# Output projection: tokens stationary and 512 channels streamed, in place of channels stationary and tokens streamed

## The chip, the cores and the metric

The kernel runs on one core of a Trainium2 chip. The metric is the time of one execution on the device in microseconds. All inputs and outputs are float32.

## What is computed

One layer of a decoder over 1,024 prompt tokens and 64 sample tokens (8 sequences of 8), with 2,048 channels. A modulated RMSNorm and one input projection feed two attention branches, `o_a` (512 wide) and `o_b` (1,024 wide). What matters here is the end:

```python
def branch_out(o_a, o_b, z_a, z_b, g_a, g_b, w_pa, w_pb, w_out):
    u_a = (o_a * silu(z_a)) @ w_pa
    u_b = (o_b * silu(z_b)) @ w_pb
    return (sigmoid(g_a) * u_a + sigmoid(g_b) * u_b) @ w_out

mod = silu(c) @ w_ada + b_ada          # shift, scale, gate = split(mod, 3)
x = x + gate * branch_out(...)         # gate: one row for the prompt, one per sample sequence
y = rmsnorm(x, g_final)
```

## The kernel before

Large products are computed as three. A float32 operand is split into a high part (ScalarE casts it to the matmul's reduced type) and a low part (VectorE subtracts the high part from the original), and PE adds high x high, low x high and high x low.

The stages before the last one (input projection, scores and top-k, attention of the prompt, then the eight sample sequences) are not touched. The last stage, from 2508 us on, works on three chunks of tokens (`COLS`): 384, 384 and 320 columns, where the last chunk holds 256 prompt and the 64 sample tokens. Channels lie on partitions, tokens in columns. For each chunk there are two loops of 16 steps.

- **Merge step c** (`merge_step`, PE's `merge`): 4 blocks of w_pa and 8 of w_pb (128x128, for 128 output channels) are stationary, the gated branch outputs `o_hi`, `o_lo` stream through: 36 matmuls. VectorE's `merge` (L1646, L1647, L1649) multiplies both results by their gate tiles and adds them into `m_raw`; ScalarE's `upper` and VectorE's `lower` split this into `m_hi` and `m_lo`. The last two merges of a chunk are combined in the first two steps of its projection.
- **Projection step c** (`out_step`, `project`): 16 blocks of w_out (for 128 output channels) are stationary, `m_hi` and `m_lo` stream: 48 matmuls into one bank. VectorE multiplies by the gate, a number for each partition (`gated`, L1663, L1666), PE turns the 128-channel result into token rows with three transposes (`turn`, L1795), VectorE adds them to the rows of x in `y_row` (`add_rows`, L1675, L1679), and ScalarE squares and sums them (`squares`, L1590). The transposes of step c come behind the matmuls of step c + 1, those of step 15 in the first merge step of the next chunk.

Weights for both loops pass through the same buffers: four of `u_raw` (1,024 KB each when full), loaded by SP in one fixed order; two of `u_hi`, cast by ScalarE (L1577), and two of `u_lo`, subtracted by VectorE (L1637). A cast into a `u_hi` buffer waits until PE is through with the step before the last (`prod_done`), a load into `u_raw` until the subtraction four steps earlier is done (`u_lo_set`).

The gate tiles of merge c (two, 192 KB each, 160 KB in the last chunk) are loaded into `gates`, which has four buffers. In `sp_merge` the order within a step is: the weights of merge c, a wait until merge c - 4 is combined, the gates of merge c:

```python
need(sp, m_set, mi - 3)
for x in range(2):
    sp.dma_start(gates[:, u, x, 0:n], scr["proj"][...][:, a:b]).then_inc(gate_landed[u], 16)
```

After the 16 merge steps SP issues the load of the chunk's rows of x into `y_row` (3,072 KB, in the last chunk 2,048 KB and 512 KB), in chunk 0 also 1,024 KB of the final norm's weights (`g_row`), and then the w_out blocks. Behind the fourth w_out block it loads the next chunk's branch outputs (`load_oz`). The finished rows of a chunk are scaled by VectorE in merge steps 4 to 6 of the next (`normal`) and stored from GpSimd's queue. At the end, the last chunk's rows are normalized with the work shared by ScalarE and VectorE and stored in six pieces.

Of the kernel before, what the change touches and what calls it, by code (L numbers as in the profile page):

```python
# [127 lines left out]
def decode_step(nc, ins, outs, scr):  # L128
    ctx = ExitStack()
    with ctx:  # L130
# [1277 lines left out]
        r_col = at("r_col", [P, 2, CW], F32, A0 + 36864)  # L1408
        sq_out = at("sq_out", [P, 3, P], F32, A0 + 52224)
        sq_sum = at("sq_sum", [P, KT, 3], F32, A0 + 47744)  # L1410
# [5 lines left out]
        gates = at("gates", [P, 4, 2, CW], F32, A0 + 143872)  # L1416
# [11 lines left out]
        gate_landed = [sem(f"gate_landed{i}") for i in range(4)]  # L1428
# [5 lines left out]
        y_out = sem("y_out")  # L1434
        r_turned = sem("r_turned")
        r_added = sem("r_added")
        r_squared = sem("r_squared")
        x_row_landed = sem("x_row_landed")
# [7 lines left out]
        y_last = sem("y_last")  # L1446
        TURN_AT = 11
        GAINED = 12 * P
# [5 lines left out]
        def quads(eng, body, alone):  # L1454


            i = 0
            while i < 4:
                j = i + 1
                if i not in alone:  # L1460
                    while j < 4 and j not in alone:
                        j += 1
                if j == i + 1:
                    for u in range(4):
                        body(4 * i + u, u, i)
# [4 lines left out]
                i = j  # L1470

# [21 lines left out]
        def sp_merge(sp):  # L1493
            sp.wait_ge(so_done, NB - 1)
            sp.wait_ge(prep_set, 6 * NB)
            for ch, (a, b) in enumerate(COLS):
                n = b - a

                def load_merge(c, u, q):
# [5 lines left out]
                    need(sp, m_set, mi - 3)  # L1505
                    for x in range(2):
                        sp.dma_start(gates[:, u, x, 0:n], scr["proj"][bass.ds(c + (T_G + x * KT), 1)][0][:, a:b])\
                            .then_inc(gate_landed[u], 16)

                def load_out(c, u, q):  # L1510
                    cols, s = bass.ds(c * P, P), c + (2 * KT * ch + KT)
                    sp.wait_ge(u_lo_set, s - 3)
                    for k0 in (0, KT // 2):
                        sp.dma_start(u_raw[:, u, k0:k0 + KT // 2, :],
                                     w_out[k0 * P:(k0 + KT // 2) * P, cols].rearrange("(k p) n -> p k n", p=P))\
                            .then_inc(u_landed[u], 16)
                    if isinstance(c, int) and c == 3 and ch + 1 < NCH:
                        load_oz(sp, ch + 1)

                quads(sp, load_merge, (0,))  # L1520
                sp.wait_ge(prod_done, 1)
                need(sp, y_stored, 16 * 3 * ch)
                whole = NP[ch] // P
                sp.dma_start(y_row[:, 0:whole, :], ins["x_prompt"][0, a:a + NP[ch], :].rearrange("(t p) n -> p t n", p=P))\
                    .then_inc(x_row_landed, 16)
                if whole < 3:
                    sp.dma_start(y_row[0:SMP, 2, :], x_tiles[QT][0]).then_inc(x_row_landed, 16)
# [4 lines left out]
                quads(sp, load_out, (0,))  # L1532
            done = TT - 3
            half = GAINED // 2
            for x in range(2):
                sp.wait_ge(y_norm, done + x + 1)
                sp.dma_start(y_tiles[TT - 3][0][:, x * half:(x + 1) * half], y_row[:, 0, x * half:(x + 1) * half])\
                    .then_inc(y_last, 16)
            sp.wait_ge(y_scaled, 1)
            sp.dma_start(y_tiles[TT - 2][0][:, 0:GAINED], y_row[:, 1, 0:GAINED]).then_inc(y_last, 16)  # L1540
            for j in range(2):
                sp.wait_ge(y_norm, done + j + 3)
                sp.dma_start(y_tiles[TT - 3 + j][0][:, GAINED:D], y_row[:, j, GAINED:D]).then_inc(y_last, 16)
            sp.wait_ge(y_scaled, 2)
            sp.wait_ge(y_norm, done + 5)
            sp.dma_start(y_tiles[TT - 1][0], y_row[0:SMP, 2, :]).then_inc(y_last, 16)
            sp.wait_ge(y_last, 16 * 6)
# [23 lines left out]
        def act_merge(act):  # L1571
# [11 lines left out]
            def squares(ch, c):  # L1583
                act.wait_ge(r_added, c + (KT * ch + 1))
                if isinstance(c, int) and c == 0 and ch:
                    act.wait_ge(y_ssum, ch)
                need(act, r_squared, c + KT * ch)
                for j, t in enumerate(TILES[ch]):
                    rows = ROWS_OF(t)
                    last = nc.scalar.activation(sq_out[0:rows, j, :], y_row[0:rows, j, bass.ds(c * P, P)], ACT.Square,  # L1590
                                                accum_out=sq_sum[0:rows, bass.ds(c, 1), j])
                last.then_inc(r_squared, 1)
# [6 lines left out]
            for ch in range(NCH):  # L1599
                def merge_step(c, u, q):  # L1600
# [4 lines left out]
                    if not isinstance(c, int) or c >= 2:  # L1605
                        upper(ch, c - 2)
                    if isinstance(c, int) and ch:
                        if c <= 2:
                            squares(ch - 1, KT - 3 + c)
# [3 lines left out]
                def out_step(c, u, q):  # L1613
                    split(c + (2 * KT * ch + KT), u, q + (8 * ch + 4), KT)
                    if isinstance(c, int) and c < 2:
                        upper(ch, KT - 2 + c)
                    if not isinstance(c, int) or c >= 3:
                        squares(ch, c - 3)
                    if isinstance(c, int) and 12 <= c < 15 and ch + 1 < NCH:
# [3 lines left out]
                quads(act, out_step, (0, 3))  # L1623
            for c in range(KT - 3, KT):
                squares(NCH - 1, c)
            root(NCH - 1)
            act.wait_ge(y_rstd, NCH)
            act.wait_ge(y_gained, 6)
            for j in (1, 2):
                t = TILES[NCH - 1][j]  # L1630
                part = y_row[0:ROWS_OF(t), j, 0:GAINED]
                nc.scalar.activation(part, part, ACT.Copy, scale=rstd[0:ROWS_OF(t), t:t + 1]).then_inc(y_scaled, 1)

        def dve_merge(dve):
# [5 lines left out]
            def merge(ch, c, u, q):  # L1640

                n, mi = WN[ch], c + KT * ch
                dve.wait_ge(gate_landed[u], q * 32 + 32)
                dve.wait_ge(prod_done, c + (2 * KT * ch + 1))
                ga, gb = gates[:, u, 0, 0:n], gates[:, u, 1, 0:n]
# [6 lines left out]
            def lower(ch, c):  # L1652
                dve.wait_ge(m_hi_set, c + (KT * ch + 1))
                at_c = (slice(None), bass.ds(c, 1), slice(0, WN[ch]))
                nc.vector.tensor_tensor(m_lo[at_c], m_raw[at_c], m_hi[at_c], ALU.subtract).then_inc(m_lo_set, 1)

            def gated(ch, c, par):
                n, np_, oi = WN[ch], NP[ch], c + KT * ch
                dve.wait_ge(prod_done, c + (2 * KT * ch + KT + 1))
                need(dve, r_turned, oi - 1)  # L1660
                gate = mod_t[:, bass.ds(c + 2 * KT, 1), :].rearrange("p o n -> p (o n)")
                if np_ < n:
                    nc.vector.tensor_tensor(r_col[:, par, np_:n].rearrange("p (b t) -> p b t", b=NB),  # L1663
                                            banks[:, 4 + par, np_:n].rearrange("p (b t) -> p b t", b=NB),
                                            gate[:, 0:NB, None].to_broadcast([P, NB, NT]), ALU.mult)
                nc.vector.tensor_scalar(r_col[:, par, 0:np_], banks[:, 4 + par, 0:np_], gate[:, 8:9], None, ALU.mult)\  # L1666
                    .then_inc(y_out, 1)

            def add_rows(ch, c, par):
                dve.wait_ge(r_turned, c + (KT * ch + 1))  # L1670
                if isinstance(c, int) and c == 0:
                    dve.wait_ge(x_row_landed, 16 * (ch + 1) + 16 * (ch == NCH - 1))
                whole = NP[ch] // P
                dst = y_row[:, 0:whole, bass.ds(c * P, P)]
                last = nc.vector.tensor_tensor(dst, banks[:, 6 + par, 0:whole * P].rearrange("p (t n) -> p t n", n=P),  # L1675
                                               dst, ALU.add)
                if whole < 3:
                    dst = y_row[0:SMP, 2, bass.ds(c * P, P)]
                    last = nc.vector.tensor_tensor(dst, banks[0:SMP, 6 + par, 2 * P:3 * P], dst, ALU.add)  # L1679
                last.then_inc(r_added, 1)  # L1680

            def sum_rows(ch):
                dve.wait_ge(r_squared, KT * (ch + 1))
                nc.vector.tensor_reduce(ssum[:, 3 * ch:3 * ch + 3], sq_sum[:].rearrange("p c t -> p t c"), AX, ALU.add)\
                    .then_inc(y_ssum, 1)
# [16 lines left out]
            def gained(j, c0, c1):  # L1702
                rows = ROWS_OF(TILES[NCH - 1][j])
                dve.wait_ge(small_in, 128)
                dve.wait_ge(r_squared, KT * (NCH - 1) + c1)
                part = y_row[0:rows, j, c0 * P:c1 * P]
                nc.vector.tensor_tensor(part, part, g_row[c0 // 8][0:rows, c0 % 8 * P:(c1 - c0 // 8 * 8) * P], ALU.mult)\
# [727 lines left out]
```

## Time and profile before

| | |
|---|---|
| median of 3 runs | 3211.28 us (3210.11 to 3213.46) |
| the profiled execution, first to last instruction | 3203.8 us |
| mean granted clock of PE | 0.993 of full speed |
| PE busy | 3119.2 us, 97% |
| VectorE, ScalarE, GpSimd busy | 1702.1, 768.7 and 276.4 us |
| last stage (merges and projections) | 2508.4 to 3203.8 us |

The profile is of one execution and counts from its first to its last instruction; the runs' times also hold what lies around that, 7.5 us by the median. PE is matrix multiplication, PEld its weight load, which runs beside it, DVE is VectorE, ACT is ScalarE, POOL is GpSimd, SPq is the DMA queue that SyncE feeds. Matmuls overlap, so a matmul's own duration in the views is longer than the distance between the starts of two. KB are 1,024 bytes.

### The profile page before, as it was taken

What the parts mean: (1) busy time and instruction counts of PE and PEld (TensorE: products, weight loads), DVE (VectorE), ACT (ScalarE), POOL (GpSimd) and SP (SyncE); (2) the same over time, 40 slices, a digit from 0 to 9 for tenths busy, and PEclk for the clock granted to TensorE, in tenths of its full rate; (3) what the DMA queues carried; (4) which work ended last, traced back from release to release, by engine and by line L of the source; (5) the groups of instructions that cost most, each with busy time, mean ns of one, the idle gap of its engine ahead of it and who ended that gap; (6) DMA issues with size and microseconds to landing.
All of it is one profiled execution on the core that took longest, in us unless ns stands there. A gap on an engine that the chain in (4) does not pass through costs nothing. (4 is left out here: it accounts for less than half of the span.)

```text
span 3203.8 us, 52657 instructions
## 1 busy us (share of the span) xinstructions
PE 3119.2 (97%) x20776; PEld 2986.7 (93%) x20787; DVE 1702.1 (53%) x2398; ACT 768.7 (24%) x1252; POOL 276.4 (9%) x460
## 2 busy tenths in 40 slices
PE   5989999999999999999999999999999999999998
PEld 4869999999999999999999999878877899999998
DVE  4578888411333354555455555556654654654654
ACT  5240000011000111211111111354433333333333
POOL 3100000000000000000000000133224110010000
PEclk8999999999999999999999999999999999999999
DMA  9832222222222222332332332751259894584673
GB/s 350 278 119 68 73 74 68 72 68 72 60 80 60 81 73 88 94 99 87 86 111 82 86 96 84 245 145 49 81 161 311 238 281 132 187 260 120 204 215 92
DMA packets 522687, 419.32 MB, mean 131 GB/s; under 512 B 19915, under 2 KB 491211, under 8 KB 519563
## 3 DMA queue, kind: packets, MB, share of 16 engines
q1 hardware_dynamic: 500532, 339.48, 37.1%
q0 software_dynamic: 22048, 78.45, 6.6%
q8 instruction: 64, 1.05, 0.1%
q14 instruction: 43, 0.35, 0.0%
HBM read 345.28 MB, written 74.68 MB: 131 GB/s over the span
## 5 line engine op out<-in xcount | busy, mean ns | idle before, releaser
L292 PE MATMUL banks<-h_hi,w_hi 128*128 128x352 f32 (+1 forms) x3552 | 1162.5, 327 | 0.0
L294 PE MATMUL banks<-h_hi,w_lo 128*128 128x352 f32 (+1 forms) x3552 | 1158.3, 326 | 0.0
L293 PE MATMUL banks<-h_lo,w_hi 128*128 128x352 f32 (+1 forms) x3552 | 1157.4, 326 | 0.0
L292 PEld LDWEIGHTS banks<-h_hi,w_hi 128*128 128x128 f32 x3552 | 666.9, 188 | 3.1 <-issue 3.0
L293 PEld LDWEIGHTS banks<-h_lo,w_hi 128*128 128x128 f32 x3552 | 669.2, 188 | 0.0
L294 PEld LDWEIGHTS banks<-h_hi,w_lo 128*128 128x128 f32 x3552 | 666.2, 188 | 0.0
L283 DVE TENSOR_TENSOR w_lo<-w_raw,w_hi 128x2048 fp32r<-128x2048 f32 x77 | 175.4, 2278 | 644.7 <-ACT w_hi L278 521.1
L371 ACT ACTIVATE col<-banks 128x384 f32<-128x384 f32 x150 | 71.2, 475 | 1024.0 <-PE banks L294 984.4
L1846 DVE MAX8 best<-work 128x8 f32<-128x1088 f32 x224 | 289.4, 1292 | 10.0
L1848 DVE MATCH_REPLACE8 work<-best,work 128x1088 f32<-128x1088 f32 x224 | 285.9, 1277 | 0.5 <-issue 0.3
L278 ACT CAST w_hi<-w_raw 128x2048 fp32r<-128x2048 f32 x77 | 146.1, 1897 | 570.4 <-PE banks L294 520.3
L1782 PE MATMUL banks<-m_hi,u_hi 128*128 128x384 f32 (+1 forms) x768 | 254.1, 331 | 0.8 <-DVE u_lo L1637 0.8
L1784 PE MATMUL banks<-m_hi,u_lo 128*128 128x384 f32 (+1 forms) x768 | 250.5, 326 | 0.0
L1783 PE MATMUL banks<-m_lo,u_hi 128*128 128x384 f32 (+1 forms) x768 | 250.2, 326 | 0.0
L1577 ACT CAST u_hi<-u_raw 128x1536 fp32r<-128x1536 f32 (+1 forms) x96 | 162.9, 1696 | 283.7 <-PE banks L1784 269.1
L1637 DVE TENSOR_TENSOR u_lo<-u_raw,u_hi 128x1536 fp32r<-128x1536 f32 (+1 forms) x96 | 194.9, 2031 | 62.0 <-ACT u_hi L1577 61.7
L2016 POOL DMA_DIRECT2D scratch_proj<-col x76 | 40.4, 531 | 1738.1 <-ACT col L371 1125.6
L1782 PE MATMUL banks<-o_hi,u_hi 128*128 128x384 f32 (+1 forms) x576 | 188.3, 327 | 1.0 <-DVE u_lo L1637 1.0
L1784 PE MATMUL banks<-o_hi,u_lo 128*128 128x384 f32 (+1 forms) x576 | 187.6, 326 | 0.0
L1783 PE MATMUL banks<-o_lo,u_hi 128*128 128x384 f32 (+1 forms) x576 | 187.6, 326 | 0.0
L386 DVE TENSOR_TENSOR rot_b<-banks,rot_sin 64x384 f32<-64x384 f32 (+1 forms) x156 | 83.1, 533 | 193.4 <-PE banks L294 188.9
L1782 PEld LDWEIGHTS banks<-m_hi,u_hi 128*128 128x128 f32 x768 | 144.2, 188 | 1.4 <-DVE u_lo L1637 1.4
(275 smaller groups left out, 3593.2 us busy)
## 6 DMA issues: line engine op xcount, KB each, us to landing
w_raw<-in_w_in SPq DMA_DIRECT2D x76, 1024.0 KB, 5.7
u_raw<-in_w_out SPq DMA_DIRECT2D x96, 512.0 KB, 5.4
scratch_proj<-col POOLq DMA_DIRECT2D x76, 544.0 KB, 3.0
ada_w<-in_w_ada SPq DMA_DIRECT2D x16, 2048.0 KB, 13.9
u_raw<-in_w_pb SPq DMA_DIRECT2D x48, 512.0 KB, 4.7
gate_w<-in_w_ada SPq DMA_DIRECT2D x16, 1024.0 KB, 7.8
u_raw<-in_w_pa SPq DMA_DIRECT2D x48, 256.0 KB, 3.2
gates<-scratch_proj SPq DMA_DIRECT2D x64, 192.0 KB, 2.5
```

The costliest lines, as they stand in the source:

```text
L278: nc.scalar.copy(w_hi[:, par, :, 0:width], raw[:, :, 0:width]).then_inc(w_hi_set, 1)
L283: nc.vector.tensor_tensor(w_lo[:, par, :, 0:width], raw[:, :, 0:width], w_hi[:, par, :, 0:width], ALU.subtract).then_inc(w_lo_set, 1)
L292: nc.tensor.matmul(dst, w_hi[:, par, k, 0:width], h_hi[:, k, a:b], start=(k == 0), stop=False)
L293: nc.tensor.matmul(dst, w_hi[:, par, k, 0:width], h_lo[:, k, a:b], start=False, stop=False)
L294: mm = nc.tensor.matmul(dst, w_lo[:, par, k, 0:width], h_hi[:, k, a:b], start=False, stop=(k == KT - 1))
L1577: nc.scalar.copy(u_hi[u % 2][:, 0:ks, :], u_raw[:, u, 0:ks, :]).then_inc(u_hi_set, 1)
L1637: nc.vector.tensor_tensor(u_lo[u % 2][:, 0:ks, :], u_raw[:, u, 0:ks, :], u_hi[u % 2][:, 0:ks, :], ALU.subtract).then_inc(u_lo_set, 1)
L1782: nc.tensor.matmul(dst, u_hi[par][:, k, :], hi[:, k, 0:n], start=(k == (whole or ks)[0]), stop=False)
L1783: nc.tensor.matmul(dst, u_hi[par][:, k, :], lo[:, k, 0:n], start=False, stop=False)
L1784: mm = nc.tensor.matmul(dst, u_lo[par][:, k, :], hi[:, k, 0:n], start=False, stop=(k == (whole or ks)[-1]))
L1846: nc.vector.max(best8[:], work[:])
L1848: nc.vector.match_replace(work[:], best8[:], work[:], TAKEN)
```

## The change

The projection is turned round. Its 16 steps become four groups of 512 output channels, each with four steps of four blocks of input channels. The 128 tokens of a tile are now stationary (a 128x128 block of `m_hi` or `m_lo`) and 512 channels of w_out stream, so that results come out as token rows: no `r_col`, no transposes. Each step has 3 tiles x 4 blocks x 3 products = 36 matmuls of 512 columns; each group writes three banks (`GROUP_BANKS`). The last tile has only 64 tokens; its stationary block holds the high part in columns 0 to 63 and the low part in 64 to 127 (VectorE writes it there in `lower`), which takes two products in place of three, and VectorE adds both halves of the result (`low_s`).

The gate is now needed as a row over channels, the same on all partitions. In merge steps 1 and 2 of chunk 0 PE transposes 8 + 8 gate columns (`turn_gates`), ScalarE copies them out, SP writes them to DRAM, waits for this, and reads them back spread over all partitions (`gate_p`, 4 x 256 KB) and, in the last chunk, over the sample rows (`gate_s`, 16 x 64 KB). `gates` shrinks from four buffers to two, and the wait ahead of its loads is for merge c - 2. A w_out block is now 4 x 128 input channels by 512 output channels, so a contiguous piece is 2,048 bytes in place of 512. Row work is done by tile and group of 512 channels, and at the end each of the three tiles goes alone through gate, add, squares, root, scaling and one store.

```diff
-        gates = at("gates", [P, 4, 2, CW], F32, A0 + 143872)
+        gates = at("gates", [P, 2, 2, CW], F32, A0 + 143872)
...
-                    need(sp, m_set, mi - 3)
+                    need(sp, m_set, mi - 1)
...
-                def load_out(c, u, q):
...
+                def load_out(s):
+                    g, kq = s // KQ, s % KQ
+                    sp.wait_ge(u_lo_set, 2 * KT * ch + KT + s - 3)
+                    for x in (0, 2):
+                        rows = slice((KQ * kq + x) * P, (KQ * kq + x + 2) * P)
+                        sp.dma_start(wide(u_raw[:, s % 4])[:, x:x + 2, :],
+                                     w_out[rows, g * GW:(g + 1) * GW].rearrange("(k p) n -> p k n", p=P))\
+                            .then_inc(u_landed[s % 4], 16)
...
                 quads(sp, load_merge, (0,))
                 sp.wait_ge(prod_done, 1)
+                if ch == 0:
+                    sp.wait_ge(gate_copied, 2)
+                    sp.dma_start(scr["resid"][0:9, :], gate_nat[:]).then_inc(gate_moved, 16)
+                    sp.wait_ge(gate_moved, 16)
+                    for g in range(GN):
+                        sp.dma_start(gate_p[g][:], scr["resid"][NB:NB + 1, g * GW:(g + 1) * GW].to_broadcast([P, GW]))\
+                            .then_inc(gate_moved, 16)
                 need(sp, y_stored, 16 * 3 * ch)
...
                     split(c + 2 * KT * ch, u, q + 8 * ch, KO)
...
                         upper(ch, c - 2)
+                    if isinstance(c, int) and ch == 0 and c in (1, 2):
+                        act.wait_ge(gate_turned, c)
+                        nc.scalar.copy(gate_nat[:, (c - 1) * 2 * GW:c * 2 * GW],
+                                       banks[0:9, 4:6, :].rearrange("p b n -> p (b n)")).then_inc(gate_copied, 1)
...
+            def gated(ch, g, j):
+                bank, cols = GROUP_BANKS[g][j], slice(g * GW, (g + 1) * GW)
...
+                    nc.vector.tensor_tensor(banks[:, bank, :], banks[:, bank, :], gate_p[g][:], ALU.mult)\
+                        .then_inc(r_gated, 1)
...
+                    nc.vector.tensor_tensor(dst, banks[0:rows, bank, :], dst, ALU.add).then_inc(r_added, 1)
...
+            def last_rows(j):
+                t = TILES[OUT][j]
                 rows = ROWS_OF(t)
+                rows_in(OUT, GN - 1, j)
...
+            def turn_gates(x):
+
+                if x:
+                    pe.wait_ge(gate_copied, x)
+                for k in range(KT // 2):
+                    tr = nc.tensor.transpose(banks[0:9, 4 + k // 4, k % 4 * P:(k % 4 + 1) * P],
+                                             mod_t[:, 2 * KT + x * (KT // 2) + k, :], ident[:])
+                tr.then_inc(gate_turned, 1)
...
+                    if isinstance(c, int) and c == 1 and ch:
+                        pe.wait_ge(r_added, 3 * GN * ch)
                     pe.wait_ge(u_lo_set, c + (2 * KT * ch + 1))
...
+                    if isinstance(c, int) and c in (1, 2) and ch == 0:
+                        turn_gates(c - 1)
...
+                            if ROWS_OF(t) < P:
+                                both = m_hi[:, k, j * P:(j + 1) * P]
+                                nc.tensor.matmul(dst, both, hi[:, x, :], start=first, stop=False)
+                                mm = nc.tensor.matmul(dst, both, lo[:, x, :], start=False, stop=last)
+                            else:
+                                high, low = m_hi[:, k, j * P:(j + 1) * P], m_lo[:, k, j * P:(j + 1) * P]
+                                nc.tensor.matmul(dst, high, hi[:, x, :], start=first, stop=False)
+                                nc.tensor.matmul(dst, low, hi[:, x, :], start=False, stop=False)
+                                mm = nc.tensor.matmul(dst, high, lo[:, x, :], start=False, stop=last)
```

## Rows read from the trace of the kernel before

**Rows 1.** The page's line of busy time, with shares of the span.
```profile
PE 3119.2 (97%) x20776; PEld 2986.7 (93%) x20787; DVE 1702.1 (53%) x2398; ACT 768.7 (24%) x1252; POOL 276.4 (9%) x460
```

**Rows 2.** Windows: length; busy (count) of PE, PEld, DVE, ACT, POOL; clock; DMA; GB/s.
```profile
2508.40:2609.70 101.30, 100.72 (x578) 99.99 (x578) 61.83 (x85) 32.22 (x33) 0.00 (x0) 1.00 0.77 228
2609.70:2748.50 138.80, 138.76 (x815) 138.24 (x816) 59.90 (x54) 48.55 (x105) 14.11 (x12) 1.00 0.61 176
2748.50:2848.40 99.90, 99.90 (x579) 99.87 (x578) 66.72 (x87) 35.01 (x45) 1.65 (x3) 1.00 0.74 230
2848.40:2986.40 138.00, 138.00 (x812) 137.51 (x811) 58.78 (x52) 47.87 (x104) 12.27 (x13) 1.00 0.57 162
2986.40:3072.20 85.80, 85.50 (x585) 85.04 (x583) 62.96 (x87) 33.39 (x45) 1.66 (x3) 1.00 0.83 245
3072.20:3189.90 117.70, 117.70 (x813) 117.46 (x813) 58.85 (x86) 43.87 (x106) 0.00 (x0) 1.00 0.46 121
3189.90:3203.80 13.90, 0.66 (x4) 0.28 (x3) 4.75 (x11) 4.33 (x9) 0.00 (x0) 0.65 0.56 189
```

**Rows 3.** Chain that ended last: start us, duration us, engine, tile, line.
```profile
2584.34 0.56 DVE gates L1646
...
2605.46 1.92 ACT u_hi L1577
...
2609.74 0.44 PE banks L1782
...
3067.92 1.91 ACT u_hi L1577
...
3072.20 0.42 PE banks L1782
```

**Rows 4.** Timeline of the SP queue: start us, duration us, operation, tensors, count.
```profile
2581.49 0.46 SPq L1503 DMA_DIRECT2D u_raw<-in_w_pb  x1
2586.24 0.88 SPq L1507 DMA_DIRECT2D gates<-scratch_proj  x2
2587.33 0.39 SPq L1524 DMA_DIRECT2D y_row<-in_x_prompt  x1
```

**Rows 5.** Timeline of VectorE, merge steps of all chunks.
```profile
2578.03 0.56 DVE L1646 TENSOR_TENSOR gates<-banks,gates 128x384 f32<-128x384 f32 x1 [2.31 <-PE banks L1784]
...
2579.69 1.75 DVE L1637 TENSOR_TENSOR u_lo<-u_raw,u_hi 128x1536 fp32r<-128x1536 f32 x1
...
2823.67 0.56 DVE L1646 TENSOR_TENSOR gates<-banks,gates 128x384 f32<-128x384 f32 x1 [2.36 <-PE banks L1784]
...
3050.82 0.49 DVE L1646 TENSOR_TENSOR gates<-banks,gates 128x320 f32<-128x320 f32 x1 [1.61 <-PE banks L1784]
```

**Rows 6.** Timeline of ScalarE, a merge step and chunk 1's turn.
```profile
2578.03 1.48 ACT L1577 CAST u_hi<-u_raw 128x1536 fp32r<-128x1536 f32 x1 [3.80 <-PE banks L1784]
...
2842.60 1.91 ACT L1577 CAST u_hi<-u_raw 128x2048 fp32r<-128x2048 f32 x1 [3.98 <-DMA u_raw<-in_w_out]
```

**Rows 7.** Timeline of PE, three-product matmuls of 512 columns.
```profile
2337.72 0.39 PE L871 MATMUL banks<-k_lo,q_hi 128*128 128x512 f32 x1
2337.94 0.39 PE L872 MATMUL banks<-k_hi,q_lo 128*128 128x512 f32 x1
```

**Rows 8.** DMA issues: KB each, median us to landing; without, beside row stores.
```profile
u_raw<-in_w_pb SPq DMA_DIRECT2D x4, 512.0 KB, 4.6
...
u_raw<-in_w_pb SPq DMA_DIRECT2D x4, 512.0 KB, 6.2
```

**Rows 9.** Windows: length, PE busy (count), granted clock, DMA share, GB/s.
```profile
24.00:26.00 2.00, 0.00 (x0) 1.00 1.09 361
...
28.00:30.00 2.00, 2.00 (x12) 0.52 1.00 415
30.00:32.00 2.00, 2.00 (x35) 1.00 0.97 400
...
58.00:60.00 2.00, 2.00 (x12) 0.50 0.99 382
```

More of the change, by code:

```diff
@@ L1620, in out_step @@
                         higher_o(act, ch + 1, c - 12)
                 quads(act, merge_step, (0,))
[L1623 to L1631, printed above, removed]
-                nc.scalar.activation(part, part, ACT.Copy, scale=rstd[0:ROWS_OF(t), t:t + 1]).then_inc(y_scaled, 1)
+                for unit in range(KT):
+                    out_step(unit)
@@ new lines, in scaled @@
+            def scaled(j):
+                t = TILES[OUT][j]
+                act.wait_ge(y_rstd, OUT + j + 1)
+                act.wait_ge(y_gained, 6)
+                part = y_row[0:ROWS_OF(t), j, 0:BY_SCALAR]
+                nc.scalar.activation(part, part, ACT.Copy, scale=rstd[0:ROWS_OF(t), t:t + 1]).then_inc(y_scaled, 1)
+            for j, t in enumerate(TILES[OUT]):
+                squares(OUT, GN - 1, j)
+                act.wait_ge(y_ssum, OUT + j + 1)
+                rows = ROWS_OF(t)
+                nc.scalar.activation(rstd[0:rows, t:t + 1], ssum[0:rows, t:t + 1], ACT.Sqrt, bias=epst[0:rows, :],
+                                     scale=1.0 / D).then_inc(y_root, 1)
+                scaled(j)
@@ L1653, in lower @@
                 dve.wait_ge(m_hi_set, c + (KT * ch + 1))
[L1654 to L1680, printed above, removed]
+                n = NP[ch]
@@ new lines, in add_rows @@
+            def add_rows(ch, g, j):
+                bank, rows = GROUP_BANKS[g][j], ROWS_OF(TILES[ch][j])
+                dst = y_row[0:rows, j, g * GW:(g + 1) * GW]
+                dve.wait_ge(r_gated, mults(ch, g, j))
+                if rows < P:
+                    nc.vector.tensor_tensor(low_s[:], low_s[:], dst, ALU.add).then_inc(r_gated, 1)
+                    dve.wait_ge(r_gated, mults(ch, g, j) + 1)
+                    nc.vector.tensor_tensor(dst, banks[0:rows, bank, :], low_s[:], ALU.add).then_inc(r_added, 1)
+                else:
+                    nc.vector.tensor_tensor(dst, banks[0:rows, bank, :], dst, ALU.add).then_inc(r_added, 1)
@@ L1775, in dve_merge @@
                     .then_inc(y_norm, 1)
+            for j in range(3):
+                last_rows(j)
         def pe_merge(pe, turn_outputs):
@@ L1837, in pe_merge @@
                 quads(pe, merge, (0,))
-                quads(pe, project, (0, 3) if ch + 1 == NCH else (0,))
-            turn(NCH - 1, KT - 1, 1)
+                for unit in range(KT):
+                    project(unit)
         block = ctx.enter_context(nc.Block())
```

278 lines of the change are left out of this document (152 added, 126 removed).

## The prediction, made before the changed kernel was run

> **What bounds the kernel now.** The page comes first: PE is busy for 97% of the span and no other engine for more than 53% [rows 1]. So a microsecond counts only where PE works or waits. The changed code is the last stage, and the windows cut it into seven pieces [rows 2]: for each of three token chunks a merge stage (101.3, 99.9 and 85.8 us) and an output projection (138.8, 138.0 and 117.7 us), then a tail of 13.9 us. In all six stages PE is busy to within 0.6 us of the whole. The chain that ended last [rows 3] shows how close the next limit is: at 2609.74 and at 3072.20 PE starts a projection on a weight block whose DMA had only just landed (2605.46 and 3067.92) and then passed through ScalarE's cast and VectorE's subtraction in 4.28 us. The SP queue [rows 4] shows why it landed late: SP issues its transfers in one fixed order, and the first w_out block stands behind the gate tiles of merge 15 and the 3,072 KB of y_row. The two steady rhythms are read from VectorE [rows 5] and ScalarE [rows 6].
>
> I write D(c) for the moment at which VectorE starts combining merge c (L1646), 0.25 us after PE has left that merge. Merges follow each other by 6.24 us in chunks 0 and 1 and by 5.28 us in chunk 2 (16 of them in 99.9 and in 85.8 us, with the edges).
>
> **Term 1, matmuls: -21.0 us.** The merge stage of chunk 1 is 576 matmuls of 384 columns and three transposes, so 99.9/576 gives 0.1729 us each. The projection of chunk 1 is 768 such matmuls (132.8 us) and 16 times three transposes, which leaves 0.33 us for three. In chunk 2 the same sum gives (117.7 - 4.9)/768 = 0.1469 us for 320 columns. The line through both is 0.406 ns a column plus 17 ns a matmul, and 0.225 us for 512. A 512-column matmul of this three-product kind starts 0.22 us before the next [rows 7]. After the change there are 576 + 576 + 512 = 1,664 of them, 374.2 us, against 394.5 us and 0.7 us of transposes that lay in the next stage: 21.0 us less. With 0.22 and 0.23 it is 29 and 12 us. The gain is no more than this, since columns rise from 835,584 to 851,968; what goes is the fixed part of 640 matmuls and the transposes.
> A rule stands against this size. The Trainium skill (TensorE: Matmul & The Clock Gate, "Back-to-back issue gap") gives about 131 ns for a 512-column matmul in a stream of weight loads and matmuls. By it the 1,664 would take 218 us and the gain would be 177 us. The rows above differ, and the sum goes by them.
>
> **Term 2, turning the gates: +11.0 us.** In chunk 0, PE transposes eight gate columns after merge 1 and eight after merge 2. ScalarE's copy of them stands in its program ahead of the cast of the next weight block, which until now ran right as PE left the step before [rows 6]. So in merge steps 2 and 3 everything is in series: eight transposes (0.9 us, by 0.33 for three), 0.25 us to ScalarE, the 1,024-column copy (1.0 us by the cast's 1.48 for 1,536), the cast 1.48, the subtraction 1.75 [rows 5], and 0.15 of handing over: 5.5 us, twice. Nothing covers it: the cast serves the very step that follows.
>
> **Term 3, chunk turns: +40.3 us.** Gate tiles go from four buffers to two. SP may load the gates of merge c only when merge c-2 is summed, before c-4. The load of gates 15, and behind it y_row and the first w_out block, so move from D(11) to D(13). Before, PE could start its projection at D(11) plus: chunk 0, 2609.74 - 2584.34 = 25.4 us; chunk 1, landing at 2842.60 [rows 6] plus 4.28, less 2823.67 [rows 5], 23.2 us; chunk 2, 3072.20 - 3050.82 = 21.4 us. Merge 15 ends four steps less 0.25 us after D(11), which covered this. From D(13) only two steps are left, 12.2 us, and in chunk 2 10.9 us at the pace of term 4. Chunk 0 also gets new transfers on SP ahead of y_row: the gate vector is written to DRAM and waited for, about 2.8 us (a small DMA; at least 2, at most the 4.6 of a 512 KB load [rows 8]), and 1,024 KB of gate rows, 3.6 us at the 5,120 KB in 18.1 us of [rows 3, 4]. Stalls: 25.4 + 6.4 - 12.2 = 19.6, 23.2 - 12.2 = 11.0, 21.4 - 10.9 = 10.5, together 41.1, less the 0.8 us which PE waits there now. Faster transfers of w_out (rows four times as long) could take off a microsecond each; I leave it in the range. Later in the projection the loads are ahead again: a step of 36 matmuls lasts 8.1 us and needs one block of 1,024 KB, 3.6 us.
> The Trainium skill (DMA: Bandwidth & Descriptors, "Bandwidth") gives 425 GB/s for long transfers, where this trace shows 290. By it term 3 would be near 22 us; no row here comes with that rate.
>
> **Term 4, the merge loop: +17 us.** The weights of merge c+3 are issued behind the gates of merge c+2, which now wait for merge c. From D(c): 3.46 us to the issue of the w_pb half (2578.03 to 2581.49 [rows 4, 5]), 4.6 us to landing [rows 8], cast 1.48, subtraction 1.75 and about 0.25 between them, 11.55 us; with the 0.25 before D(c) this is 11.8 us for two steps. Chunks 0 and 1 have 12.48, so it stays covered by 0.3 us a step. Chunk 2 has 10.56, so it slows by 0.6 us in each of 14 steps, 8.7 us. While rows of the previous chunk are stored, w_pb takes 6.2 us [rows 8] and the combining runs late behind row work; two steps are then about 14.5 us. For four steps this adds 5 us in chunk 2 and 3 in chunk 1. Bounds: 5 us if transfers get faster when the queue empties, 28 if the delay lasts twice as many steps.
>
> **Term 5, the clock: +7.5 us.** After an idle stretch that held 24 to 26 us the granted clock was 0.52 from 28 to 30 us and 1.00 after 30 [rows 9], that is 1.2 in place of 2.4 GHz for about 3 us, or 1.5 us of lost work. Five new pauses of over 4 us are to come (two in term 2, three in term 3): 7.5 us. Bounds: 0 if the clock holds; 4 us each if half speed lasts as it does up to 60 us [rows 9].
>
> **Term 6, the tail: +2 us.** Now 13.9 us [rows 2]. Afterwards the three tiles of the last group pass one by one through multiply, add (0.69 us each by 0.56 for 384 columns), squares 0.8, sum, root and reciprocal 0.9, two scalings 1.1 and hand-overs: 4.6 us a tile, 6 for the sample tile, which has two operations more. The first may begin 4.5 us before PE ends, so VectorE is done 10.5 us after PE, and a 512 KB store follows (5.3 with its issue): 15.9 us. Bounds -1 and +5.
>
> Row arithmetic within a projection costs nothing: 4.2 us in four steps of 8.1, beside a subtraction of 2.3 us a step. Without that cover each 512-column tile would cost 1.4 us. The gate broadcasts to the sample rows (1,024 KB) lie behind four loaded blocks.
>
> **Sum.** -21.0 + 11.0 + 40.3 + 17 + 7.5 + 2 = +56.8 us on a span of 3203.8, 3260.6 us. The median of the runs is 7.5 us above this span; carried over, 3268 us.
>
> **Rivals.**
> Cheap turns: the queue is nearly empty when y_row is issued, so half of term 3, and the merge loop stays covered. -21 + 11 + 20 + 2 = +12, 3223 us. For it: a w_out load lands in 5 us when nothing stands before it. Against: y_row alone takes most of the wait, in three chunks.
> Other side: the w_out blocks are not held up by y_row at all. Then each turn needs 3.5 + 5 + 4.3 = 12.8 us against 12.2, no pause there is long enough to lower the clock, and -21.0 + 11.0 + 1.5 + 1 + 2 = -5.5 gives 3206 us. It decides if a block lands within 8 us of y_row's issue; before, it took 18.1.
> Heavy: the store phase holds the merge loop through all of it and half speed lasts, 17 + 15 and 7.5 + 10 for terms 4 and 5: 3293 us.
> Matmul rate: if a long matmul overlapped its neighbours so far that 512 columns cost no more than 320 do now, 0.147 us, the 1,664 would take 245 us, 129 less than in term 1: 3139 us. [rows 7] show 0.22 and more, so it gets 1 in 100. The Trainium skill's rule cited in term 1 is of this kind, with a lower figure still.
>
> **Numbers.** Forecast 0.75, cheap turns 0.10, other side 0.07, heavy 0.07, matmul rate 0.01. The range runs from 3236 (terms 3 and 4 by their low bounds, no loss of clock) to 3298 (both high). It leaves out the other side and most of the cheap turns. A change of under 0.2%, 6.4 us, can't be told from none. Slower 0.91, same 0.04, faster 0.05.
>
> **What would show it.** PE gaps of about 20, 11 and 10 us at the three first projection matmuls, each ended by VectorE's u_lo, with ScalarE waiting for the w_out DMA; two gaps of 4.6 us in merge steps 2 and 3 of chunk 0; projections of 130, 130 and 115 us without their gaps; merge steps of 5.9 us in chunk 2 and 6.2 in chunk 1. The forecast is wrong if w_out lands within 8 us of y_row, or if the 512-column matmuls don't start 0.225 us apart.

## The result, and the profile after

The changed kernel takes 3273.07 us, median of 4 runs (3270.08 to 3275.43), against 3210.7 us for the kernel before, median of 4 runs (3207.12 to 3213.46) beside them. The ratio is 1.0197, 95% interval 1.0183 to 1.0212: slower by 2.0%, well clear of no change. The forecast was 3268 us in a range of 3236 to 3298. The medians differ by 62.4 us. The spans of the two profiled executions, 3269.8 and 3203.8 us, differ by 66.0, because the profiled execution of before lay about 5 us below its median. A run's time is 1.5 us above its own span (3271.29 for 3269.8), also in the repeated runs of the kernel before (3206.01 for 3204.5), so of the 7.5 us between median and span before only 1.5 lie around the span.

The first view is PE's waits from 2505 us to the end: engine, tile and line, what it waited for, then us in total, number of waits, longest wait.

```profile
PE banks L1902 <- DVE u_lo L1674: 36.7, 4, 16.6
PE banks L1839 <- DVE u_lo L1674: 28.1, 13, 4.6
```

Line 1902 is the projection's first product, line 1839 that of a merge. They wait 64.8 us in 17 places, always for VectorE's low part of the weights. Before, the same waits were 1.9 us in 3. Where they lie shows in PE's timeline; the last bracket is the idle time ahead of the matmul.

```profile
2528.12 0.69 PE L1839 MATMUL banks<-o_hi,u_hi 128*128 128x384 f32 x1 [4.26 <-DVE u_lo L1674]
...
2542.53 0.69 PE L1839 MATMUL banks<-o_hi,u_hi 128*128 128x384 f32 x1 [4.26 <-DVE u_lo L1674]
...
2643.09 0.80 PE L1902 MATMUL banks<-u_hi,m_hi 128*128 128x512 f32 x1 [16.62 <-DVE u_lo L1674]
...
2891.82 0.79 PE L1902 MATMUL banks<-u_hi,m_hi 128*128 128x512 f32 x1 [9.39 <-DVE u_lo L1674]
...
3137.89 0.80 PE L1902 MATMUL banks<-u_hi,m_hi 128*128 128x512 f32 x1 [10.46 <-DVE u_lo L1674]
```

Two gaps of 4.26 us stand in merge steps 2 and 3 of chunk 0, and gaps of 16.6, 9.4 and 10.5 us where each chunk turns from its merges to its projection. The other 19.8 us are 18.5 us of waits in the merge steps of chunks 1 and 2, 1.0 us at the stage's start and 0.3 us in a projection. ScalarE's timeline ahead of the first gap shows how it comes about.

```profile
2523.90 1.00 ACT L1628 COPY gate_nat<-banks 9x1024 f32<-9x1024 f32 x1 [13.33 <-PE banks L1850]
2524.81 1.47 ACT L1598 CAST u_hi<-u_raw 128x1536 fp32r<-128x1536 f32 x1
```

ScalarE has waited for PE's transposes (L1850), copies their result, and only then casts the weights of the step that PE is to do next.

The windows without the three turn gaps answer to those of [rows 2] (length; busy time of PE, PEld, DVE, ACT, POOL; clock; DMA; GB/s).

```profile
2509.60:2626.50 116.90, 108.36 (x594) 106.47 (x594) 60.15 (x83) 29.34 (x31) 0.00 (x0) 0.94 0.52 152
2643.10:2775.50 132.40, 132.40 (x576) 109.47 (x577) 58.32 (x46) 39.09 (x38) 15.84 (x12) 0.99 0.49 163
2775.50:2882.40 106.90, 100.99 (x577) 99.59 (x575) 64.78 (x84) 31.81 (x37) 1.65 (x3) 1.00 0.65 206
2891.80:3025.00 133.20, 132.91 (x576) 109.54 (x577) 61.18 (x46) 38.45 (x38) 10.20 (x13) 0.98 0.46 150
3025.00:3127.40 102.40, 89.80 (x577) 87.43 (x575) 61.52 (x98) 29.63 (x36) 1.66 (x3) 0.97 0.66 200
3137.90:3255.90 118.00, 118.00 (x512) 97.36 (x512) 60.84 (x59) 35.59 (x38) 0.00 (x0) 0.98 0.39 122
3255.90:3269.80 13.90, 0.15 (x1) 0.00 (x0) 6.69 (x14) 4.33 (x8) 0.00 (x0) 0.69 0.54 189
```

The projections are 132.4, 133.2 and 118.0 us, where they were 138.8, 138.0 and 117.7. All three merge stages are longer: 116.9, 106.9 and 102.4 us for 101.3, 99.9 and 85.8. The tail is the same 13.9 us. The clock column is below 1.00 where PE restarts after a gap.

SP's queue at the turn of chunk 0 answers to [rows 4], and ScalarE's timeline shows what came of it.

```profile
2615.91 0.88 SPq L1522 DMA_DIRECT2D gates<-scratch_proj  x2
2617.06 0.34 SPq L1538 DMA_DIRECT2D scratch_resid<-gate_nat  x1
2619.49 1.77 SPq L1541 DMA_DIRECT2D gate_p<-scratch_resid  x4
2621.30 0.43 SPq L1545 DMA_DIRECT2D y_row<-in_x_prompt  x1
2621.78 0.96 SPq L1551 DMA_DIRECT2D g_row<-in_g_final  x2
2622.78 14.00 SPq L1530 DMA_DIRECT2D u_raw<-in_w_out  x8
```

```profile
2638.81 1.90 ACT L1598 CAST u_hi<-u_raw 128x2048 fp32r<-128x2048 f32 x1 [20.61 <-DMA u_raw<-in_w_out]
```

SP issues the gates of merge 15 at 2615.91, 10.6 us before PE is through with merge 15 (2643.09 less the gap of 16.62); before, it was 23 us ahead of that. The gate vector's write is waited for until 2619.49, four loads of gate rows, y_row and g_row go first, and the first w_out block, issued at 2622.78, lands at 2638.8. ScalarE has waited 20.6 us for it.

The chain of waits in chunk 2 shows the loop that the prediction's term 4 describes (start, duration, what).

```profile
3036.78 0.50 DVE m_raw L1686
3037.68 0.43 SPq L1522
3038.95 4.35 DMA u_raw<-in_w_pb
3043.40 1.49 ACT u_hi L1598
...
3048.47 1.28 DVE y_row L1753
...
3050.59 0.50 DVE m_raw L1686
3051.81 1.10 SPq L1522
3053.58 5.42 DMA u_raw<-in_w_pb
3059.10 1.48 ACT u_hi L1598
```

m_raw is done, SP loads the gates, then the weights behind them; these land 4.4 and 5.4 us later, are cast and subtracted, and PE goes on. VectorE's scaling of the previous chunk's rows (y_row, L1753) lies on this chain too, ahead of the next combining. Before, the chain ran on PE through the merge steps and left it only at D(11) of chunks 0 and 2, for the turn [rows 3].

### The profile page after: what moved, and what is told of

Same layout as the page of the kernel before. It is cut to its first block and busy times, and to the rows that moved or that the text cites. A ratio compares the mean times of both kernels' runs of the same rounds, so it can differ in the third digit from the quotient of the medians.

```text
span 3269.8 us, 50294 instructions
## 1 busy us (share of the span) xinstructions
PE 3122.8 (96%) x20019; PEld 2917.2 (89%) x20019; DVE 1709.3 (52%) x2371; ACT 743.1 (23%) x1041; POOL 274.8 (8%) x460
## 5 line engine op out<-in xcount | busy, mean ns | idle before, releaser
L1902 PE MATMUL banks<-u_hi,m_hi 128*128 128x512 f32 x512 | 202.0, 395 | 36.7 <-DVE u_lo L1674 36.7
L1903 PE MATMUL banks<-u_hi,m_lo 128*128 128x512 f32 x512 | 201.4, 393 | 0.0
L1904 PE MATMUL banks<-u_lo,m_hi 128*128 128x512 f32 x512 | 201.1, 393 | 0.0
L1902 PEld LDWEIGHTS banks<-u_hi,m_hi 128*128 128x128 f32 x512 | 97.6, 191 | 58.4 <-DVE u_lo L1674 38.1
```

Of the source, the lines that this page charges most:

```text
L1902: nc.tensor.matmul(dst, high, hi[:, x, :], start=first, stop=False)
L1903: nc.tensor.matmul(dst, low, hi[:, x, :], start=False, stop=False)
L1904: mm = nc.tensor.matmul(dst, high, lo[:, x, :], start=False, stop=last)
```

## The experiments

Every ratio is against runs of the kernel before on the same chip. `before_two_gates` and `before_order` change the kernel before, all others the changed one.

**Two gate buffers alone** (`before_two_gates`).

```diff
-        gates = at("gates", [P, 4, 2, CW], F32, A0 + 143872)
+        gates = at("gates", [P, 2, 2, CW], F32, A0 + 143872)
...
-                    need(sp, m_set, mi - 3)
+                    need(sp, m_set, mi - 1)
```

> The kernel before with one part of the change alone: two gate buffers in place of four and the wait for merge c - 2; projection, transposes and row work stay as they were. Theory (the buffers cost the time, through SP's order): the three chunk turns stall by 25.4 - 12.2 = 13.2, 11.0 and 10.5 us, less 0.8; the merge stages of chunks 1 and 2 grow as they did in the changed kernel, by about 7 and 16 us; three restarts at half clock, 4.5 us. Together +61 us, 3272 us. Rival (the new projection with its row work is what costs, the buffers are hidden): within 5 us of 3211.

Measured: 3268.8 us, ratio 1.0192 (1.0175 to 1.0209), 62 us more. PE's timeline at the three turns:

```profile
2622.32 0.69 PE L1782 MATMUL banks<-m_hi,u_hi 128*128 128x384 f32 x1 [13.02 <-DVE u_lo L1637]
...
2878.61 0.69 PE L1782 MATMUL banks<-m_hi,u_hi 128*128 128x384 f32 x1 [10.27 <-DVE u_lo L1637]
...
3130.77 0.63 PE L1782 MATMUL banks<-m_hi,u_hi 128*128 128x320 f32 x1 [12.18 <-DVE u_lo L1637]
```

The gaps are 13.0, 10.3 and 12.2 us for a forecast of 13.2, 11.0 and 10.5, and the merge stages of chunks 1 and 2 are 106.1 and 100.2 us without them, 6 and 14 us longer. The two lines of this diff cost as much as the whole change. The rest of it, matmuls, gate turning, gate rows and row work, comes out even next to them.

**The copies of the turned gates a step later** (`copy_later`).

```diff
-                    if isinstance(c, int) and ch == 0 and c in (1, 2):
-                        act.wait_ge(gate_turned, c)
+                    if isinstance(c, int) and ch == 0 and c in (2, 3):
+                        act.wait_ge(gate_turned, c - 1)
```

> The changed kernel with ScalarE's two copies of the turned gates each one merge step later, behind the cast instead of ahead of it. Theory: the two gaps of 4.26 us and their slow restarts go, the transposes stay: -11.5 us, 3261 us. Rival (the transposes themselves and their place on PE cost the time): less than 3 us, 3271 us.

Measured: 3261.31 us, ratio 1.0165 (1.0148 to 1.0182), by the ratios 10 us less than the changed kernel. Both gaps of 4.26 us are gone, and the merge stage of chunk 0 is 102.7 us for 116.9. So 14.2 us of this stage hung on the place of two ScalarE instructions in their program, and the 16 transposes cost 1.4 us at most (102.7 for 101.3). The span fell by 10.0 us only: in this execution the last stage starts 2.2 us later (2511.81 for 2509.59), and the stages behind the first turn take 2 us more.

**Gates behind the next weights** (`gates_step_later`). SP issues the weights of merge c and then the gates of merge c - 1.

```diff
+                def load_gates(c, v):
+                    need(sp, m_set, c + (KT * ch - 1))
...
                 def load_merge(c, u, q):
...
-                    need(sp, m_set, mi - 1)
...
+                    if not isinstance(c, int) or c:
+                        load_gates(c - 1, (u - 1) % 2)
```

> The changed kernel with SP issuing the gates of merge c - 1 behind the weights of merge c, so that weights no longer stand behind the wait for a merge two steps back; still two buffers. Gates 15 stay ahead of y_row. Theory: the merge stages fall back to 99.9 and 85 us, from 106.9 and 102.4, the turns stay as they are or grow by 0.6 us: -23 us, 3250 us. Rival (the merge stages are slow because of contention with the stores of rows, or because VectorE is late): less than 8 us, above 3265 us.

Measured: 3253.21 us, ratio 1.0138 (1.0121 to 1.0154), by the ratios 19 us less. The merge stages of chunks 1 and 2 without their turn gaps are 100.0 and 88.6 us, and one wait of 1.85 us is left in them. The turn gaps grow to 16.95, 10.0 and 12.3 us, 2.8 us in all, where 0.6 at most was expected. With two buffers as before, the order on the queue alone takes the loop's cost away. The rivals, traffic of the stores and a late VectorE, are left with the last 3 us as long as the weights don't stand behind the gates.

**y_row behind four w_out blocks** (`rows_behind`).

```diff
                 for unit in range(KT):
                     load_out(unit)
+                    if unit == 3:
+                        load_rows_of_x()      # gate vector, gate rows, y_row, g_row
                     if unit == 3 and ch + 1 < NCH:
                         load_oz(sp, ch + 1)
```

> The changed kernel with the gate vector's round trip, y_row and g_row moved behind the first four w_out blocks on SP. Theory: the first block lands 5 us after its issue at D(13) + 3, so PE could start at D(13) + 12.3 against 12.2 and 10.9: the gaps of 16.6, 9.4 and 10.5 us shrink to about 1.5 in all, no slow restart there: -35 - 5 = -40 us, 3233 us. Rival (the blocks are late because their own wait for gates 15 is late, whatever is loaded ahead): the gaps keep more than half their size, above 3252 us.

Measured: 3248.95 us, ratio 1.0123 (1.0106 to 1.0139), 24 us less, not 40. The gaps at the turns shrink to 1.1, 1.8 and 2.9 us, 5.8 in all where about 1.5 was expected, and a new one of 9.05 us opens in step 5 of the first projection. PE's timeline and then SP's:

```profile
2627.78 0.50 PE L1906 MATMUL banks<-u_hi,m_hi 128*128 128x512 f32 x1 [1.06 <-DVE u_lo L1678]
...
2669.74 0.80 PE L1906 MATMUL banks<-u_hi,m_hi 128*128 128x512 f32 x1 [9.05 <-DVE u_lo L1678]
```

```profile
2617.34 5.32 SPq L1530 DMA_DIRECT2D u_raw<-in_w_out  x8
2622.76 0.39 SPq L1539 DMA_DIRECT2D scratch_resid<-gate_nat  x1
2632.11 1.77 SPq L1542 DMA_DIRECT2D gate_p<-scratch_resid  x4
2633.92 0.43 SPq L1546 DMA_DIRECT2D y_row<-in_x_prompt  x1
...
2635.96 14.68 SPq L1505 DMA_DIRECT2D z_raw<-scratch_proj  x2
2650.68 12.75 SPq L1530 DMA_DIRECT2D u_raw<-in_w_out  x8
```

The write of the gate vector now stands behind 4,096 KB of weights, and SP waits from 2622.76 to 2632.11 for it. Behind that wait come gate rows, y_row, g_row and the next chunk's branch outputs, and only then the fifth w_out block. The expectation missed a wait inside the block that was moved. That wait is a third of the 28 us between the two groups of w_out; the issue of the branch outputs (`z_raw`, 14.7 us) is half. No run separates the two.

**All three orders** (`combined`), with the gate vector written out before the first w_out block and waited for after the fourth, gates 15 behind the third, and the branch outputs behind the eighth. Of the diff only the turn is shown; the merge loop and ScalarE's copies are as in the runs above.

```diff
                 if ch == 0:
                     sp.wait_ge(gate_copied, 2)
                     sp.dma_start(scr["resid"][0:9, :], gate_nat[:]).then_inc(gate_moved, 16)
-                    sp.wait_ge(gate_moved, 16)
...
+                def load_rows_of_x():
+                    if ch == 0:
+                        sp.wait_ge(gate_moved, 16)
...
                 for unit in range(KT):
+                    if unit == 3:
+                        load_gates(KT - 1, 1)
                     load_out(unit)
-                    if unit == 3 and ch + 1 < NCH:
+                    if unit == 3:
+                        load_rows_of_x()
+                    if unit == 7 and ch + 1 < NCH:
                         load_oz(sp, ch + 1)
```

> The changed kernel with all three orders mended: ScalarE's copies one step later, gates of merge c - 1 behind the weights of merge c, gates 15 behind the third w_out block, y_row, g_row and the gate rows behind the fourth, the gate vector written out ahead of the first without a wait, and the next chunk's outputs loaded behind the eighth block in place of the fourth. Theory: all gaps but about 2.5 us go, projections of 130.5, 130.5 and 115 us, merge stages of 103, 100 and 85 us, tail of 15.7: 13 us below the kernel before, ratio 0.996. Rival (VectorE, ScalarE or DMA can't feed the new projection once the gaps no longer hide it): a ratio above 1.000.

Measured: 3195.23 us, ratio 0.9959 (0.9945 to 0.9973): 0.4% faster than the kernel before, clear of no change, and by the ratios 2.3% faster than the changed one. PE's waits in the whole stage and its windows, one for each projection:

```profile
PE banks L1851 <- DVE u_lo L1686: 2.4, 1, 2.4
```

```profile
2612.30:2742.90 130.60, 130.60 (x578) 108.14 (x577) 58.22 (x45) 40.55 (x38) 15.84 (x12) 1.00 0.58 202
2842.70:2973.30 130.60, 130.60 (x578) 108.17 (x577) 57.37 (x45) 39.90 (x38) 12.46 (x13) 1.00 0.52 174
3060.80:3176.90 116.10, 116.10 (x514) 95.94 (x512) 60.58 (x57) 37.06 (x38) 0.00 (x0) 1.00 0.47 146
```

With nothing to wait for, the projections last 130.6, 130.6 and 116.1 us. The one wait of 2.4 us is in the merge stage of chunk 2.

**Three products for the sample tile** (`combined_three`).

```diff
-                                both = m_hi[:, k, j * P:(j + 1) * P]
-                                nc.tensor.matmul(dst, both, hi[:, x, :], start=first, stop=False)
-                                mm = nc.tensor.matmul(dst, both, lo[:, x, :], start=False, stop=last)
+                            r = ROWS_OF(t)
+                            high, low = m_hi[:, k, j * P:j * P + r], m_lo[:, k, j * P:j * P + r]
...
```

> Combined without the sampled high and low parts in one stationary tile: the last tile takes three products of 64 stationary columns like the others, and VectorE two operations in place of four. Theory (a matmul costs by its streamed columns, whatever is stationary): 64 more matmuls of 0.2265 us, 14.5 us, less 1.4 us of VectorE's tail: +13 us against combined, ratio 1.000. Rival (a half-filled stationary tile is loaded or used faster): less than 8 us.

Measured: 3205.27 us, ratio 0.9989 (0.9980 to 0.9998), 10 us more than `combined`. The window of the last projection:

```profile
3063.60:3194.90 131.30, 131.30 (x578) 97.68 (x576) 57.07 (x51) 37.05 (x38) 0.00 (x0) 1.00 0.42 130
```

It is 15.2 us longer, 131.3 for 116.1, for 64 more matmuls; the tail is 11.3 us for 13.9. The matmuls with 64 stationary columns start 0.230 us apart (twelve of them from 3069.10 to 3071.63), those with 128 columns 0.227. The half-empty stationary tile streams no faster.

**The order of loads in the kernel before** (`before_order`): y_row and g_row behind the fourth w_out block, the branch outputs behind the eighth.

```diff
-                    if isinstance(c, int) and c == 3 and ch + 1 < NCH:
+                    if isinstance(c, int) and c == 3:
+                        load_rows_of_x()
+                    if isinstance(c, int) and c == 7 and ch + 1 < NCH:
                         load_oz(sp, ch + 1)
...
```

> The kernel before with y_row and g_row behind the fourth w_out block and the next chunk's outputs behind the eighth, nothing else. Theory (with four gate buffers the late landing cost only the 0.8 us that PE waits at the turns): no measurable difference, ratio 0.9995 to 1.0000. Rival (the order is worth as much there as in the changed kernel): 3 us or more less.

Measured: 3205.9 us, ratio 0.9990 (0.9981 to 0.9999). The estimate is 3 us less, more than was expected, and the interval reaches from nothing to 6 us; theory and rival are not told apart. `combined` is another 10 us below this, so at least the larger part of its gain is the projection's.

**A tail with interleaved tiles** (`combined_tail`): VectorE takes the next tile's gate and sum while ScalarE squares the one before, in place of one tile after the other.

```diff
-            for j in range(3):
-                last_rows(j)
+            rows_in(OUT, GN - 1, 0)
+            rows_in(OUT, GN - 1, 1)
+            sum_of(0)
+            rows_in(OUT, GN - 1, 2)
+            inverse_of(0)
+            sum_of(1)
+            scale_of(0)
...
```

> The same with the last three tiles interleaved: VectorE takes up the next tile's gate and sum while ScalarE squares the one before. Theory (the tail is a chain through VectorE, tile by tile): 3 us less than combined. Rival (the tail is set by the stores): no difference.

Measured: 3194.28 us, ratio 0.9958 (0.9945 to 0.9972), no difference. SP's stores in `combined` and then in `combined_tail`:

```profile
3176.72 4.35 SPq L1579 DMA_DIRECT2D out_y_prompt<-y_row  x2
3186.20 0.51 SPq L1579 DMA_DIRECT2D out_y_sample<-y_row  x1
```

```profile
3181.29 1.59 SPq L1579 DMA_DIRECT2D out_y_prompt<-y_row  x2
3183.55 0.59 SPq L1579 DMA_DIRECT2D out_y_sample<-y_row  x1
```

VectorE finishes 3 us earlier, but the first store starts 4.6 us later, and 2,560 KB then have to go out in the last 9 us. From the issue of the last store to the end it takes 7.0 us, for 4.6 in `combined`. So the chain through VectorE was shortened as expected and was not the limit alone; that the stores' transfers are the other limit is the likely reading.

**Row scaling in halves** (`after_halves`, `combined_halves`), and with it a tail that finishes the first tile first (`combined_halves_tail`).

```diff
-                        if 4 <= c < 7:
-                            normal(ch - 1, c - 4)
+                        if 4 <= c < 10:
+                            normal(ch - 1, (c - 4) // 2, (c - 4) % 2)
```

> The changed kernel with VectorE's scaling of the previous chunk's rows spread over merge steps 4 to 9 in halves of 1.28 us, in place of 2.5 us in each of steps 4, 5 and 6. Theory (in chunks 1 and 2 the scaling makes VectorE late with m_raw, which now holds up gates and weights): the merge stage of chunk 2 shrinks from 102.4 us without its turn gap by 4 to 5 us, that of chunk 1 by about 3: -7 us, 3266 us. Rival (the stores' traffic is what slows the loop): within 2 us of 3273.

> Combined with the same spreading. Theory: the one gap left, 2.4 us in chunk 2 where VectorE has 6.2 us of work in a step of 5.28, goes: ratio 0.9952 against 0.9959. Rival: no difference.

> Combined, the spreading, and a tail in which the first tile is finished first and only the second and third are interleaved. Theory from the tail without gain in combined_tail (there the first store left 4.6 us later, and three stores share the queue): the first store leaves as early as in combined and the last 1.5 us earlier, 1 us less than combined_halves. Rival (the stores' bandwidth sets the end): no difference.

Measured, in this order: 3271.47 us, ratio 1.0196 (1.0182 to 1.0210); 3190.44 us, 0.9941 (0.9928 to 0.9955); 3190.47 us, 0.9940 (0.9926 to 0.9953). In the changed kernel the spreading brings nothing: in the profiled execution (3277 us, the second longest of five) the merge stages are 109.7 and 101.3 us without their turn gaps, for 106.9 and 102.4. This does not clear VectorE, because spreading doesn't take the scaling off the chain. From the chain that ended last in `after_halves`:

```profile
3058.53 1.20 DVE y_row L1753
```

Such a piece of 1.2 us stands there in each of three rounds of two steps, where the changed kernel has pieces of about 2.5 us in two.

In `combined` the spreading removes the gap in the merge stage of chunk 2, which goes from 87.5 to 84.5 us. The tail brings nothing more, as its rival said. These two have the lowest times, 0.6% below the kernel before, but their intervals overlap that of `combined`.

## Why the prediction was right, point by point

The direction and the mechanisms came out: two gaps in merge steps 2 and 3, three at the turns, and a merge loop that SP's order slows. The total came out as 66.0 us between the spans and 62.4 between the medians, for a forecast of 56.8. That it is so near is partly luck: terms 1, 4 and 5 were too low by 14.9 us together, terms 2, 3 and 6 too high by 7.7. The terms, against differences between the profiled stages:

| term | forecast | measured | from |
|---|---|---|---|
| 1, matmuls | -21.0 | -17.2 | projections of `combined`, 377.3 us, against 394.5 |
| 2, turning the gates | +11.0 | +9.9 | two gaps of 4.26 us and 1.4 us of transposes |
| 3, chunk turns | +40.3 | +35.7 | gaps of 16.6, 9.4 and 10.5 less 0.8 |
| 4, merge loop | +17 | +23.6 | 106.9 - 99.9 and 102.4 - 85.8 |
| 5, clock | +7.5 | +12 | 1.8, 2.6 and 1.9 in the projections, 5.7 in merges 2 and 3 |
| 6, tail | +2 | 0 | 13.9 for 13.9 |

They add up to 64.0. The 0.8 us taken off in term 3 lie in the merge windows of before already, and the last stage starts 1.2 us later; with both it is the 66.0. For the 7.5 us that the forecast carried over from span to median, the runs show 1.5 and the spread between executions.

**Term 1** has the right mechanism and a size that is a little off: a 512-column matmul takes 130.6/576 = 0.2267 us, not 0.225. The line through 320 and 384 columns was drawn too flat. Most of the gain comes from the sample tile's two products (15.2 us of projection, less 2.6 us of tail, in `combined_three`). Without them the new form is level with the old one: `combined_three` stands at 0.9989 and `before_order` at 0.9990. The figure of 131 ns that the Trainium skill gives (TensorE: Matmul & The Clock Gate, "Back-to-back issue gap") holds for none of the 1,664 matmuls. In `combined` they start 0.22 to 0.24 us apart at a granted clock of 1.00, that is 2.4 GHz. 512 cycles at that clock are 213 ns, and the distance is 13 ns more; with 384 columns (0.173 us) and 320 (0.147 us) it is 13 and 14 ns more as well.

**Term 2** was right to a few tenths in its gaps (4.26 us for 4.6). `copy_later` shows the cause, since the transposes stay and the gaps go.

**Term 3** was too high by 3 us in chunk 0 and by 1.6 us in chunk 1. In chunk 0, 6,144 KB came in 19.3 us (2619.49 to 2638.81), 326 GB/s, where I had used 290. Nor is it so that no row comes near 425: [rows 9] has 415 GB/s, and the changed kernel 390 from 2643 us on (below), each over 2 us. That chunk 2 came out exactly, 10.5 us, is luck: the last two merge steps took 11.5 us from D(13), where I had used 10.9, and PE could start at D(13) + 22.0, not 21.4. By term 4's own pace of 11.8 us for two steps it should have been 11.55. That the wait for a merge two steps back moved the turn is shown by `before_two_gates`; that the rows ahead of w_out on the queue are the other half is shown by `rows_behind`. The range used low and high bounds of this term that the prediction doesn't state, so its ends can't be worked out again.

**Term 4** named the right loop, as `gates_step_later` shows, and is 6.6 us below the measured 23.6. Most of that is not waiting. PE's waits in the merge steps of chunks 1 and 2 are 5.9 and 12.6 us, 18.5 in all for the 17 of the forecast. Combinings two steps apart show the same in chunk 2: 13.8, 15.5 and 14.7 us while rows are stored, where 14.5 was forecast, then 11.7, 12.1 and 11.6 for a forecast of 11.8. The slow phase lasted six steps, not four; and for chunk 1 the sum itself slipped, since two rounds of 14.5 for 12.48 us are 4 us and not 3. Some 3.4 us of the rest are half clock: after waits of 3.53 us (to 3062.49) and 4.58 us (to 3079.58) in chunk 2 PE fell to 1.2 GHz. The last 1.7 us stay open. Both causes that I had named for the slow rounds are on the chain: the weights land in 5.4 and 6.5 us for 4.4 to 5.0 otherwise, and the row scaling takes 1.2 to 2.5 us a round. How the delay divides between them stays open, because no run takes one away alone.

**Term 5** was too low in the price of a restart, and counted two restarts too few. Clock windows of PE (length, PE busy and count, granted clock, DMA share, GB/s) behind the first gap, behind the turn of chunk 0, and behind the two waits in chunk 2's merge steps:

```profile
2529.00:2531.00 2.00, 2.00 (x8) 0.50 0.00 0
...
2533.00:2535.00 2.00, 2.00 (x10) 0.71 0.94 259
...
2643.00:2645.00 2.00, 1.91 (x5) 0.50 1.06 390
2645.00:2647.00 2.00, 2.00 (x7) 0.55 1.05 377
...
3063.00:3065.00 2.00, 2.00 (x10) 0.55 0.87 242
...
3081.00:3083.00 2.00, 2.00 (x9) 0.50 0.17 38
```

After the first gap of 4.26 us PE worked at half clock from 2528.1 to about 2534.2, which cost 3.0 us; after the one of 16.6 us from 2643.1 to about 2646.8, 1.9 us. The longer pause had the shorter half speed, so one price for all restarts was wrong, and why it is so stays open. The five restarts of the forecast cost 12 us for 7.5; with the two in the merge loop, seven cost some 15. The Trainium skill (the same page, "Why this matters for your kernels") asks for no long idle gaps between bursts of matmuls, because PE's clock falls back to half after them; these rows agree.

**Term 6** was 2 us too high, in both of its parts: VectorE ends 9.2 us after PE (3265.1 for 3255.9), where 10.5 was forecast, and the last store took 4.6 us, where 5.3 was.

Of the rivals, cheap turns and the other side needed a w_out block within 8 us of y_row's issue; it took 17.5 us (2621.30 to 2638.81). The matmul rate needed 0.147 us. The heavy case had the sign of what terms 4 and 5 missed, but they missed 11 us, less than half of its 25.

## What to carry to other kernels

When a change takes buffers from a stream, look at the queue that loads the stream before looking at the stream: a wait that moves two steps later holds up everything behind it, here weights and the first block of the next phase. The gate tiles themselves were never late: no wait of VectorE's combining is for their load. Put the load that a busy engine needs next ahead of large loads that are needed later, and ahead of any wait for a buffer. A copy that waits for the end of a step must not stand ahead of the work that the next step needs; one place later it was free. And shortening the last engine's chain gained nothing here, neither with a first store that left later nor with one that left as early.

## What the runs showed that was not expected

The half clock after a pause did not grow with the pause: PE worked 6 us at half clock after 4.3 us of idling, and 3.7 us after 16.6 us. Two w_out blocks behind one another landed 2.7 us apart (casts that waited for them began at 2638.81 and 2641.54), which is 384 GB/s, with contiguous pieces of 2,048 bytes; the loads of the kernel before, with pieces of 512 bytes and y_row among them, came at 290 GB/s. Which of these differences counts, no run separates. And a stationary tile filled to the half cost as much per matmul as a full one (0.230 and 0.227 us), so that filling it with the low part was worth most of the projection's gain: 10 of the 13 us by which `combined` is below the kernel before.
